# Projection stage of an NSA and S5 decoder step: the swapped halves of the queries by a permutation matmul in place of DMA copies

### What does this kernel compute?

```python
def rms_norm(x, g):
    xf = x.astype(jnp.float32)
    y = xf * lax.rsqrt(jnp.mean(xf * xf, axis=-1, keepdims=True) + EPS)
    return (y * g.astype(jnp.float32)).astype(x.dtype)

def nsa_project(xn, w_in, pos):
    b, t = xn.shape[0], xn.shape[1]
    proj = jnp.einsum('btd,de->bte', xn, w_in)
    q = proj[..., :Q_W].reshape(b, t, N_HEADS, HEAD_DIM)
    kv = proj[..., Q_W:Q_W + 6 * KV_W].reshape(b, t, 6, N_KV_HEADS, HEAD_DIM)
    gates = jax.nn.sigmoid(proj[..., Q_W + 6 * KV_W:].astype(jnp.float32)).astype(xn.dtype)
    gates = gates.reshape(b, t, N_HEADS, 3)
    return (q, rope(q, pos), gates, kv[:, :, 0], kv[:, :, 1], rope(kv[:, :, 2], pos), kv[:, :, 3],
            rope(kv[:, :, 4], pos), kv[:, :, 5])
```

### Which lines change?

A 128x128 permutation matrix `c_swap` is loaded at the start. For each block `m` of the queries, two matmuls (one for each half of 260 tokens) with this matrix as the stationary operand write the swapped rows into PSUM banks 6 and 7, where VectorE multiplies them by the sine table; the 32 DMA copies and one of the two buffers are gone. The swap of block `m-1` is put behind the product of block `m`, and that of the last block behind the stage's query product. With it come: the spread of the norm's factors one block earlier (banks 6 and 7 are used by it too), the squares of ScalarE between its copies of `hT` instead of behind them, all of `xT` and `hT` waited for ahead of the first product, and the product's banks counted from 0 instead of 4.

```diff
 # SyncE
-                sp.dma_start(rope_t[:], c.dram["c_ropeT"]).then_inc(table_landed, 16)
+                for b, name in ((swap, "c_swap"), (rope_t, "c_ropeT")):
+                    sp.dma_start(b[:], c.dram[name]).then_inc(table_landed, 16)
...
-                def swap_q(m):
-
-                    sp.wait_ge(q_kept, 2 * (m + 1))
-                    if m >= 2:
-                        sp.wait_ge(roped, m - 1)
-                    for to in range(4):
-                        src = to ^ 1
-                        sp.dma_start(swapped[m % 2][32 * to:32 * to + 32, :], c.qT[32 * src:32 * src + 32, m, :]).then_inc(swap_landed[m % 2], 16)
-
                 for j in range(2, nblk):
-                    for m in ((0, 1, 2), (3, 4, 5, 6), (7,))[j - 2]:
-                        swap_q(m)
 # TensorE
+                def swap_q(m):
+
+                    pe.wait_ge(q_kept, 2 * (m + 1))
+                    if m >= 1:
+                        pe.wait_ge(swap_freed, m)
+                    for h in range(2):
+                        mm = nc.tensor.matmul(ps[:, 6 + h, 0:HALF], swap[:], c.qT[:, m, h * HALF:(h + 1) * HALF],
+                                              start=True, stop=True)
+                    mm.then_inc(swapped, 1)
...
+                pe.wait_ge(h_kept, 2 * (QT + 1))
+                pe.wait_ge(x_kept, 2 * (QT + 1))
                 pe.wait_ge(g_kept, 1)
-                pe.wait_ge(x_kept, 6)
...
-                            if step == 1:
-                                pe.wait_ge(x_kept, 2 * (QT + 1))
-                            if step == 2:
-                                pe.wait_ge(h_kept, 2 * (QT + 1))
                             for k in range(KD):
                                 start_bank(k)
-                                mm = nc.tensor.matmul(ps[:, bank_of(step), 0:HALF], w[:, j, k, m * P:(m + 1) * P],
+                                mm = nc.tensor.matmul(ps[:, step % 6, 0:HALF], w[:, j, k, m * P:(m + 1) * P],
...
+                        if j * 4 + m == 0:
+                            spread_rs()
                         if j * 4 + m == 1:
-                            spread_rs()
+                            pe.wait_ge(rs_kept, 1)
+                            pe.wait_ge(table_landed, 48)
+                        if j * 4 + m >= 1:
+                            swap_q(j * 4 + m - 1)
                     pe.drain().then_inc(block_read, 1)
+                swap_q(KD - 1)
                 pe.wait_ge(s5_in, 16 * 7)
-                pe.wait_ge(rs_kept, 1)
+                pe.wait_ge(swap_freed, KD)
 # ScalarE, in the loop over the ten copies of hT
-                for t in range(QT + 1):
-                    n = rows_of(t)
-                    if t >= 1:
-                        act.wait_ge(squared, t)
-                    nc.scalar.activation(junk[0:n], xr[0:n, t, :], ACT.Square, accum_out=stat[0:n, 0, t:t + 1]).then_inc(squared, 1)
+                    if kk == 1:
+                        if t >= 1:
+                            act.wait_ge(squared, t)
+                        nc.scalar.activation(junk[0:n], xr[0:n, t, :], ACT.Square, accum_out=stat[0:n, 0, t:t + 1]).then_inc(squared, 1)
 # VectorE
                 def rope_q(m):
-                    dve.wait_ge(swap_landed[m % 2], 64 * (m // 2 + 1))
-                    linked(nc.vector.tensor_mul(swapped[m % 2][:], swapped[m % 2][:], rope_t[:, 1, :]))
+                    dve.wait_ge(swapped, m + 1)
+                    if m >= 1:
+                        dve.wait_ge(roped, m)
+                    for h in range(2):
+                        cols = slice(h * HALF, (h + 1) * HALF)
+                        linked(nc.vector.tensor_mul(tmp[:, cols], ps[:, 6 + h, 0:HALF], rope_t[:, 1, cols]))
+                    dve.sem_inc(swap_freed, 1)
                     linked(nc.vector.tensor_mul(c.qrT[:, m, :], c.qT[:, m, :], rope_t[:, 0, :]))
-                    nc.vector.tensor_add(c.qrT[:, m, :], c.qrT[:, m, :], swapped[m % 2][:]).then_inc(roped, 1)
+                    nc.vector.tensor_add(c.qrT[:, m, :], c.qrT[:, m, :], tmp[:]).then_inc(roped, 1)
```

More of the change, by code:

```diff
@@ L65, in constants @@
     sin_t = np.tile(np.concatenate([-sin.T, sin.T]), (2, 1))
+    swap = np.zeros((P, P), np.float32)
+    for m in range(P):
+        swap[m // HD * HD + (m % HD + half) % HD, m] = 1.0
     q = np.arange(P)
@@ L81, in constants @@
     return {
-        "c_ident": np.eye(P, dtype=np.float32), "c_ropeT": np.stack([cos_t, sin_t], 1),
+        "c_ident": np.eye(P, dtype=np.float32), "c_swap": swap, "c_ropeT": np.stack([cos_t, sin_t], 1),
         "c_rope": rows, "c_causal": causal, "c_cmask": cmask.reshape(P, -1), "c_own": own,
@@ L1456, in stage_project @@
     block_read, filled, freed = c.sem("proj_block_read"), c.sem("proj_bank_filled"), c.sem("proj_bank_freed")
-    q_kept, roped = (c.sem(f"proj_{x}") for x in ("q_kept", "q_roped"))
-    swap_landed = [c.sem(f"proj_swap_landed{s}") for s in range(2)]
+    q_kept, swapped, swap_freed, roped = (c.sem(f"proj_{x}") for x in ("q_kept", "q_swapped", "swap_freed", "q_roped"))
     link, written, parts_kept, parts_summed = c.sem("proj_link"), c.sem("proj_written"), c.sem("proj_parts_kept"), c.sem("proj_parts_summed")
@@ L1475, in stage_project @@
         tmp = c.buf("proj_tmp", [P, T], ctx=mine)
-        swapped = [tmp, c.buf("q_swapped", [P, T], ctx=mine)]
+        swap = c.buf("swap", [P, P], ctx=mine)
         rope_t = c.buf("rope_t", [P, 2, T], ctx=mine)
@@ L1487, in stage_project @@
         ORDER_KV = (1, 2, 0)
-        def bank_of(n):
-            return (n + 4) % 6
         def freed_of(i, t):
@@ L1626, in gate_product @@
                     start_bank(k, ahead)
-                    mm = nc.tensor.matmul(ps[0:n, bank_of(step + ahead), 0:3 * NH], c.xT[:, k, t * P:t * P + n], wg[:, k, :],
+                    mm = nc.tensor.matmul(ps[0:n, (step + ahead) % 6, 0:3 * NH], c.xT[:, k, t * P:t * P + n], wg[:, k, :],
                                           start=(k == 0), stop=(k == KD - 1))
@@ L1637, in _ @@
                             start_bank(k)
-                            mm = nc.tensor.matmul(ps[:, bank_of(step), :], c.xT[:, k, t * P:(t + 1) * P], w[:, i % 2, k, :],
+                            mm = nc.tensor.matmul(ps[:, step % 6, :], c.xT[:, k, t * P:(t + 1) * P], w[:, i % 2, k, :],
                                                   start=(k == 0), stop=(k == KD - 1))
@@ L1657, in _ @@
                     pe.wait_ge(parts_kept, i + 1)
-                    nc.tensor.matmul(ps[0:NB, bank_of(step), :], sel[:], parts, start=True, stop=True).then_inc(filled, 1)
+                    nc.tensor.matmul(ps[0:NB, step % 6, :], sel[:], parts, start=True, stop=True).then_inc(filled, 1)
                     step += 1
@@ L1694, in _ @@
                         act.wait_ge(filled, step + 1)
-                        nc.scalar.mul(c.kv[0:n, t, b, :], ps[0:n, bank_of(step), :], rs_tok[0:n, 0, t:t + 1]).then_inc(freed, 1)
+                        nc.scalar.mul(c.kv[0:n, t, b, :], ps[0:n, step % 6, :], rs_tok[0:n, 0, t:t + 1]).then_inc(freed, 1)
                         step += 1
@@ L1698, in _ @@
                             act.wait_ge(filled, step + 1)
-                            nc.scalar.activation(c.gates[0:n, t, :], ps[0:n, bank_of(step), 0:3 * NH], ACT.Exp, scale=rs_tok[0:n, 1, t:t + 1])\
+                            nc.scalar.activation(c.gates[0:n, t, :], ps[0:n, step % 6, 0:3 * NH], ACT.Exp, scale=rs_tok[0:n, 1, t:t + 1])\
                                 .then_inc(freed, 1)
@@ L1736, in rope_q @@
                 def rope_q(m):
-                    dve.wait_ge(swap_landed[m % 2], 64 * (m // 2 + 1))
-                    linked(nc.vector.tensor_mul(swapped[m % 2][:], swapped[m % 2][:], rope_t[:, 1, :]))
+                    dve.wait_ge(swapped, m + 1)
[5 more added lines that the diff above has]
+                    dve.sem_inc(swap_freed, 1)
                     linked(nc.vector.tensor_mul(c.qrT[:, m, :], c.qT[:, m, :], rope_t[:, 0, :]))
-                    nc.vector.tensor_add(c.qrT[:, m, :], c.qrT[:, m, :], swapped[m % 2][:]).then_inc(roped, 1)
+                    nc.vector.tensor_add(c.qrT[:, m, :], c.qrT[:, m, :], tmp[:]).then_inc(roped, 1)
                 dve.wait_ge(rs_kept, 1)
-                dve.wait_ge(table_landed, 32)
+                dve.wait_ge(table_landed, 48)
                 for m in range(KD):
@@ L1747, in _ @@
                         dve.wait_ge(filled, step + 1)
-                        nc.vector.tensor_mul(c.qT[:, m, cols], ps[:, bank_of(step), 0:HALF], rs[:, cols]).then_inc(q_kept, 1)
+                        nc.vector.tensor_mul(c.qT[:, m, cols], ps[:, step % 6, 0:HALF], rs[:, cols]).then_inc(q_kept, 1)
                     if m >= 1:
```

### Where does the old version spend its time?

One profiled execution on the slowest core, in us unless ns is written; L12 is line 12 of the kernel. 1 busy time (PEld: TensorE's weight loads), 2 busy tenths in 40 slices (PEclk: granted clock), 3 DMA queues, 4 the chain that ended last, 5 costly groups with the idle time before them and its releaser, 6 DMA issues. The chain is left out here.

```text
span 1582.0 us, 24910 instructions
## 1 busy us (share of the span) xinstructions
PE 1485.0 (94%) x9295; PEld 1186.7 (75%) x9295; DVE 842.9 (53%) x1893; ACT 415.2 (26%) x1061; POOL 359.7 (23%) x488
## 2 busy tenths in 40 slices
PE   8999978787887899999999999899999999999997
PEld 7734767654454588888888888778888888888886
DVE  3332233666644379566476661781285556676513
ACT  3011323567642034333410000334251111000001
POOL 0000300255563035999000006463000000000000
PEclk9999999899998899999999999999999999999998
DMA  6446353120059723536433431523113213232201
GB/s 215 141 127 159 109 174 108 34 75 2 1 165 348 228 99 126 185 136 216 172 98 120 132 108 34 212 109 115 53 54 107 98 63 107 85 102 80 81 27 54
DMA packets 141514, 184.30 MB, mean 116 GB/s; under 512 B 31322, under 2 KB 99618, under 8 KB 140370
## 3 DMA queue, kind: packets, MB, share of 16 engines
q1 hardware_dynamic: 137586, 172.21, 33.5%
q0 software_dynamic: 3808, 10.49, 2.0%
HBM read 163.42 MB, written 29.69 MB: 122 GB/s over the span
## 5 line engine op out<-in xcount | busy, mean ns | idle before, releaser
L2383 POOL TENSOR_SCALAR att_p<-att_p,att_tot,gates 128x512 f32<-128x512 f32 (+3 forms) x128 | 79.4, 631 | 75.6 <-DVE att_tot L2305 75.6
L288 PE MATMUL psum<-xT,l_w 128*128 128x260 f32 x384 | 88.5, 392 | 5.2 <-PEq L113 3.4
L1638 PE MATMUL psum<-proj_w,xT 128*128 128x512 f32 x192 | 90.7, 606 | 0.0
L942 PE MATMUL psum<-xT,l_w 128*128 128x260 f32 x384 | 86.7, 388 | 2.6 <-PEq L113 2.6
L288 PEld LDWEIGHTS psum<-xT,l_w 128*128 128x128 f32 x384 | 74.8, 196 | 17.9 <-issue 5.3
L942 PEld LDWEIGHTS psum<-xT,l_w 128*128 128x128 f32 x384 | 74.0, 193 | 14.4 <-issue 2.7
L2298 DVE CUSTOM_DVE_ANT_0 att_p<-psum,causal 128x512 f32<-128x512 f32 (+3 forms) x128 | 57.3, 485 | 45.2 <-PE psum L2148 45.1
L958 PE MATMUL psum<-l_up_t,l_w_sums 128*128 128x260 f32 x336 | 78.2, 382 | 0.0
L1962 PE MATMUL psum<-cmp_xt,cmp_w 64*128 64x256 f32 (+2 forms) x640 | 75.0, 374 | 0.3 <-DVE cmp_xt L1888 0.3
L2148 PE MATMUL psum<-att_kT,qrT 64*128 64x512 f32 (+3 forms) x256 | 54.8, 506 | 21.6 <-DVE att_low L2298 21.6
L2353 ACT ACTIVATE att_p<-att_p,att_low 128x512 f32<-128x512 f32 (+3 forms) x128 | 71.0, 559 | 5.0 <-DVE att_low L2298 4.9
(11 more groups left out here) (547 smaller groups left out, 3098.1 us busy)
## 6 DMA issues: line engine op xcount, KB each, us to landing
l_w<-in_mlp_w SPq DMA_DIRECT2D x16, 2048.0 KB, 8.5
l_w<-in_mlp_w SPq DMA_DIRECT2D x32, 1024.0 KB, 5.3
proj_w<-in_nsa_w_in SPq DMA_DIRECT2D x4, 2048.0 KB, 8.9
cmp_raw<-in_cache_kv_cmp SPq DMA_DIRECT2D x32, 256.0 KB, 3.0
xT<-in_cache_kv_cmp SPq DMA_DIRECT2D x32, 256.0 KB, 3.1
sa_more<-in_cache_kv_sel POOLq DMA_DIRECT2D x52, 128.0 KB, 8.4
sa_more<-in_cache_kv_sel SPq DMA_DIRECT2D x44, 128.0 KB, 8.7
l_w<-in_nsa_w_o SPq DMA_DIRECT2D x2, 2048.0 KB, 12.8
```

Source lines behind the costliest of these rows:

```text
L288: mm = nc.tensor.matmul(ps[:, n % 8, 0:HALF], w[s][:, k, m * P:(m + 1) * P], src[:, kk, cols(h)], start=(kk == 0), stop=(kk == last))
L942: mm = nc.tensor.matmul(ps[:, n % 8, 0:HALF], w[s][:, k, m * P:(m + 1) * P], src[:, kk, cols(h)], start=(kk == 0), stop=(kk == last))
L1638: mm = nc.tensor.matmul(ps[:, bank_of(step), :], c.xT[:, k, t * P:(t + 1) * P], w[:, i % 2, k, :], start=(k == 0), stop=(k == KD - 1))
L2383: ve.tensor_scalar(pr[:, n % PR, par, 0:w], pr[:, n % PR, par, 0:w], tot[:, n % PR, par:par + 1], c.gates[:, i, gate:gate + 1], ALU.mult, ...
```

### What were the times without the change?

| | us |
|---|---|
| time, median of 3 (1583.63 to 1589.47) | 1585.15 |
| profiled execution, its own time | 1583.63 |
| its span | 1582.0 |
| TensorE matmul busy (PE) | 1485.0 (94%) |
| VectorE busy (DVE) | 842.9 (53%) |
| ScalarE busy (ACT) | 415.2 (26%) |
| GpSimd busy (POOL) | 359.7 (23%) |

### Faster or slower?

The kernel now needs 0.83% more time.

| | before | after |
|---|---|---|
| time, median of 15 runs, us | 1587.41 (1580.8 to 1593.93) | 1599.12 (1591.4 to 1608.72) |
| ratio, 95% interval | | 1.0083 (1.0061 to 1.0104) |
| profiled execution, its own time, us | 1583.63 | 1604.14 |

The kernel became slower by 0.83%, that is 9.7 to 16.5 us of 1587.41, with 13.2 us in the middle; the two medians of 15 runs lie 11.7 us apart. The two profiled executions lie 20.5 us apart: the one of before is among its shorter ones, the one of after among its longer ones, so up to 8.8 us of what separates their traces can be spread between executions.

The account below looks back on a forecast made before the run. The prediction took the stage to be bound by TensorE's matmul stream and summed swaps 7.1, start 5.9 and tail 2.5 to 15.5 us more, later stages shifting by as much: 1600.5 us, range 1594 to 1604 us.

Parts of the forecast that it names:

- The swaps, 7.1 us of TensorE's work: On TensorE in the query product: sixteen added matmuls of 260 columns, 32 records at 0.221 us each, add 7.1 us.
- The removed wait of VectorE for DMA copies: VectorE's wait for the swapping DMA, 7.91 us at its longest, goes; TensorE did not wait for it, so no gain.
- The start, 5.9 us: First query product waits for all ten hT copies, four squares between them; starts near 19.1 instead of 13.23 us.
- The factors ready before the spread: Norm's factors should be ready before the spread, one block (7.1 us) after the first product's start; no wait there.
- The tail, 2.5 us: Last swap and the transposes behind it wait for VectorE's bank reads: about 1.2 us idle each time, 2.5 together.
- Later stages are unchanged and start later by as much: Behind the query product's stage: later stages keep their lengths and shift by the whole sum, 15.5 us.
- The rival that the forecast had named: Later stages' transfers and side engines, not TensorE, set their ends and absorb the shift: about 1586 us; within 0.5%: chance 0.06.

### Why the prediction's total held while two of its steps missed

The forecast was 15.5 us more, 1600.5 us; the medians rose by 11.7 us to 1599.12 (9.7 to 16.5 by the ratio's interval).

The main cause of the slowdown is TensorE standing still, and then running at half its clock, at both ends of the query product. It ends the projection stage 19.4 us later in the profiled executions, and 12.2 of these go when the early start is put back and the last swap is moved behind other work (stage end 193.90 against 181.68 us); the ratio to before then falls from 1.0083 (1.0061 to 1.0104) to 1.0020 (0.9997 to 1.0044). The late start is the part of this that the times show by itself: alone in the kernel before it cost 0.46% (0.25 to 0.66), and putting the early start back into the changed kernel left 0.50% (0.24 to 0.77) of the 0.83. The other 7.2 us at the stage's end are the swaps' sixteen matmuls.

Point by point:

- **The swaps, 7.1 us of TensorE's work: right.** With only this work left of the change, the stage ended 7.17 us later. The removed wait of VectorE for DMA copies (up to 7.91 us) gave TensorE nothing, as forecast.
- **The start, 5.9 us: mis-sized, and incomplete.** The first product did wait for the last copy of `hT`, but started 4.63 us later and not 5.9: a square with its accumulator read holds ScalarE for 1.05 us between copies, and the forecast had added the lengths of the two rows, 1.08 and 0.21, which overlap (1.0 of the 1.3 us, for four squares). What it left out is larger than that error: in the sparse stretch ahead of the product the granted clock fell from 1.00 to 0.50, and the first block took 9.65 us instead of 7.18, 2.47 more. Together 7.1 us. With the late start alone in the kernel before, the first 64 records of the product lost about as much (16.54 us instead of 14.27), and with the early start put back into the changed kernel they ran at the full pace. By the Trainium skill, page "TensorE: Matmul & The Clock Gate", section "HAM oscillation — how this bites in real kernels", waiting between matmuls can put TensorE back to its slow state, so that the next work starts cold. This trace shows such a start behind idle gaps of 0.91 and 2.81 us, at a price of 2.47 us.
- **The factors ready before the spread: right.** In the changed kernel the spread follows the first block without a gap (27.35 us).
- **The tail, 2.5 us: right in its idle time, incomplete in its price.** TensorE waited twice for VectorE to read the banks of the swaps; the gaps measured 1.19 and 1.49 us, 2.68 together. The clock fell here as well: the next tile took 9.52 us instead of 7.13, 2.39 more. With the last swap moved behind that tile, gaps and fall were gone (7.11 us).
- **"Later stages are unchanged and start later by as much": held in the two traces, not shown for the time.** The terms measured in the trace, 7.1 + 4.63 + 2.47 + 2.68 + 2.39 = 19.3, match the stage's end (+19.4), and from there to the end of the span it took 1407.5 us in all before and 1408.1 after. The times rose by less, by 11.7 us in the medians and by 16.5 at most. If the stage ends 19.4 us later in every execution, then 2.9 us or more of the shift do not reach the end on average; one trace of each kernel cannot show that.

So the forecast total came close partly by luck: it put the start 1.3 us too high, lacked 4.9 us for two falls of the clock, and the times rose by less than the traced stage end.

Where a part of the shift would be lost stays open. The compress stage behind this one (from its first transposes to the start of its last product) took 109.4 us in the trace of before and 105.9 in that of after, and 102.6 to 115.9 with the same code in the other kernels. Two things differ between before and after there: TensorE waited 14.4 and 12.6 us for page loads, and was busy for 94.0 and 92.1 us. The DMA copies are not the reason: with them put back into the matmul kernel the stage took 109.0 us, and with nothing but matmuls added to the kernel before it took 109.7, although in both the time between two batches of page loads fell from 27.2 and 27.8 us to between 24.0 and 24.6. The granted clock differs more. In the traces of before, of after and of the changed kernel with its early start back, the first 10 us of this stage ran at 1.00, and TensorE was busy in it for 91.8 to 94.0 us; in the other five they ran at 0.55 to 0.64, and it was busy for 98.2 to 103.8. One trace of each kernel cannot tell whether the time at which the stage starts decides this, or chance. The rival that the forecast had named, later transfers and side engines absorbing all of the shift (1586 us), is out; that they absorb some of it is neither shown nor excluded.

### What carries over to other kernels?

When work is moved onto the engine that bounds a stage, count first what its new waits do to that engine at the two ends of the stage; here a start 4.6 us later, 2.7 us of idle time at the tail and 4.9 us of slower clock behind the two moved the stage's end by more than the 7.2 us of moved work. A hand-over between two engines at the end of a loop is best put behind a piece of work that needs neither result: the last swap behind one tile of the next product, and the transposes behind the second, ended the stage 5.9 us earlier in the trace (0.5 of it by an earlier first product), though six runs were too few to show it in the time. And what is needed first (the copies that free the first product) should not be queued on one engine behind what is needed a block later (the squares): each square ahead of a copy held it up by 1.05 us.

### What was not expected of the hardware?

- Two gaps of 1.19 and 1.49 us with 1.11 us of matmuls between them were followed by a granted clock of 0.50; in the two kernels traced with these gaps the next tile took 9.52 and 9.99 us, in two with the last swap moved behind that tile 7.11 and 7.10.
- In the kernel before with only the late start, the clock column read 1.00 between 18 and 22 us although the first 64 records took 16.54 us instead of 14.27. The pace of equal matmuls can show a slow stretch that the clock's own column does not; that it was the clock here is argued from the changed kernel's like start (9.65 us instead of 7.18 at 0.50).
- The time of one and the same kernel goes with its mean granted clock: in 28 runs of the kernel before, from 1577.79 us at 0.983 to 1596.28 at 0.966 (correlation -0.95). This spread of 18.5 us is larger than the change's whole effect, and a single profiled execution carries it.
